# Transposing P and the inverse sums in halves of 64 rows, and at other places of the attention steps

**Profiler page.** How to read it: one execution, slowest core, us unless ns; L and a number is a source line. 1 busy time by engine, 2 the same in 40 slices (tenths; PEclk the granted TensorE clock), 3 DMA queues, 4 the chain that set the end, 5 groups by cost and what they waited for, 6 DMA issues and landing times.

```text
span 266.2 us, 4201 instructions; the slowest of 8 cores (265.6 to 266.2 us)
## 1 busy us (share of the span) xinstructions
PE 256.8 (96%) x1687; PEld 222.9 (84%) x1687; DVE 165.3 (62%) x321; ACT 128.2 (48%) x219; POOL 21.2 (8%) x23
## 2 busy tenths in 40 slices
PE   8799999999999999999999999999999999999990
PEld 7588879988889999999988888888888888888870
DVE  1578064522444566666988697686876655876574
ACT  3377736321222533543763945746646644344531
POOL 2000020000000399200000000000000000000000
PEclk9999999999999999999999999999999999999998
DMA  6999989999988966556417232220006999552004
GB/s 144 314 316 345 325 303 244 137 148 163 252 202 235 287 172 204 169 169 204 125 61 191 89 116 85 78 78 2 0 2 179 308 308 308 174 150 77 0 18 140
DMA packets 13331, 45.41 MB, mean 171 GB/s; under 512 B 1520, under 2 KB 2544, under 8 KB 13184
## 3 DMA queue, kind: packets, MB, share of 16 engines
q1 hardware_dynamic: 11952, 39.33, 48.0%
q10 hardware_dynamic: 1360, 5.82, 11.3%
HBM read 44.07 MB, written 4.22 MB: 181 GB/s over the span
## 4 chain that ended last, share of the span: by engine, by line
PE 91%; DMA 3%; issue 1%; DVE 1%; ACT 1%; SPq 0%; POOLq 0%; POOL 0%; DVEq 0%
PE ps L809 26%; PE ps L811 25%; PE ps L810 25%; PE ps L862 4%; PE ps L900 4%; DMA xt_raw<-xt 3%; PE ps L870 3%; PE ps L890 1%; PE ps L882 1%; PE ps L877 1%; PE ps L919 1%; PE ps L909 1%; PE ps L906 1%; PE ps L978 0%; DVE act_lo L519 0%
## 5 line engine op out<-in xcount | busy, mean ns | idle before, releaser
L331 ACT ACTIVATE w_hi<-w_raw 128x1024 fp32r<-128x1024 f32 x57 | 60.4, 1059 | 70.2 <-PE ps L811 65.5
L501 DVE TENSOR_TENSOR w_lo<-w_raw,w_hi 128x1024 fp32r<-128x1024 f32 x57 | 70.2, 1234 | 30.0 <-ACT w_hi L331 29.9
L809 PE MATMUL ps<-act_hi,w_hi 128*128 128x256 f32 (+2 forms) x208 | 63.0, 303 | 0.0
L810 PE MATMUL ps<-act_lo,w_hi 128*128 128x256 f32 (+2 forms) x208 | 62.9, 302 | 0.0
L811 PE MATMUL ps<-act_hi,w_lo 128*128 128x256 f32 (+2 forms) x208 | 62.6, 301 | 0.0
L809 PE MATMUL ps<-w_hi,act_hi 128*128 128x512 f32 x138 | 56.7, 411 | 1.6 <-DVE w_lo L513 1.6
L811 PE MATMUL ps<-w_hi,act_lo 128*128 128x512 f32 x138 | 54.1, 392 | 0.0
L810 PE MATMUL ps<-w_lo,act_hi 128*128 128x512 f32 x138 | 53.8, 390 | 0.0
L809 PEld LDWEIGHTS ps<-act_hi,w_hi 128*128 128x128 f32 x208 | 39.6, 191 | 1.6
L811 PEld LDWEIGHTS ps<-act_hi,w_lo 128*128 128x128 f32 x208 | 39.6, 190 | 1.4
L810 PEld LDWEIGHTS ps<-act_lo,w_hi 128*128 128x128 f32 x208 | 39.6, 191 | 1.3
(11 more groups left out here) (130 smaller groups left out, 313.1 us busy)
## 6 DMA issues: line engine op xcount, KB each, us to landing
w_raw<-w SPq DMA_DIRECT2D x57, 512.0 KB, 5.3
x_sq<-x_rows SPq DMA_DIRECT2D x6, 512.0 KB, 16.9
rel_rows<-rel_line ACTq DMA_DIRECT2D x1, 3072.0 KB, 27.0
xt_raw<-xt SPq DMA_DIRECT2D x7, 384.0 KB, 11.3
bias<-rel_rows ACTq DMA_DIRECT2D x1, 2560.0 KB, 15.6
x_rows<-x_rows SPq DMA_DIRECT2D x2, 512.0 KB, 8.2
out<-out_rows SPq DMA_DIRECT2D x4, 192.0 KB, 2.6
w_raw<-w SPq DMA_DIRECT2D x2, 256.0 KB, 5.7
```

What stands on the lines that cost most here:

```text
L331: act.activation(w_hi[:, u % SLOTS, :], w_raw[:, u % RAW_SLOTS, :], ACT.Copy).then_inc(hi_ready, 1)
L501: dve.tensor_tensor(w_lo[:, u % SLOTS, :], w_raw[:, u % RAW_SLOTS, :], as_f32(w_hi[:, u % SLOTS, :]), ALU.subtract).then_inc(lo_ready, 1)
L809: pe.matmul(out_ap, lh, rh, start=start, stop=False)
L810: pe.matmul(out_ap, lh, rl, start=False, stop=False)
```

**Timings so far.**

| | us |
|---|---|
| median of 3 runs (267.80 to 269.46) | 267.88 |
| the profiled execution | 267.99 |
| its span on the slowest core | 266.2 |
| PE busy | 256.8 (96%) |
| loads of stationary operands (beside PE) | 222.9 (84%) |
| DVE busy | 165.3 (62%) |
| ACT busy | 128.2 (48%) |

**Computes.**

```python
def hybrid_layer(x, ...):
    h = rms_norm(x, g_pre)
    qa, ka, va, za, qb, kb, vb, zb, gl = jnp.split(h @ w_in, IN_SPLITS, axis=-1)
    ya = chunked_relbias_attention(qa, ka, va, rel_bias)      # 8 heads, a band of 9 chunks of 64 keys
    yb = sliding_window_gqa_sinks(qb, kb, vb, sinks)          # 8 query heads, 2 key heads, ALiBi, sinks
    ya, yb = ya * jax.nn.silu(za), yb * jax.nn.silu(zb)
    gates = jax.nn.sigmoid(gl).reshape(b, s, 2, D_MODEL)
    merged = gates[:, :, 0] * (ya @ w_branch_a) + gates[:, :, 1] * (yb @ w_branch_b)
    return x + rms_norm(merged @ w_out, g_post)
```

**Patch.** All 15 transposes of a step are cut in two. A half takes 64 rows of the source as the stationary operand (64x128) and the matching 64x64 corner of the identity as the moving one, and writes 128x64. The upper and the lower rows go to the two banks BANK_PT, a slot of 64 columns per transposed tile. The copies behind them take the halves from both banks again: ACT's two copies take one bank each with a stride, DVE's read both banks in one instruction. The inverse sums no longer have transposes of their own behind the values; they stand first in `turn_rest`, and `share` is made in `p_turned`, ahead of the two copies. So `turn_rest` waits for `inv_ready`, and the values wait for `share` and both copies. Of softmax_args the part of branch B is split off and follows `p_turned`.

In steps 1 to 6 `turn_a` stands directly behind the scores and `turn_rest` between the two whole gate units. Steps 0 and 7 keep the order of their dense units.

```diff
             def p_turned(s):
-                for j in range(2):
-                    act.wait_ge(turn[j], s + 1)
-                    act.activation(pa[:, s % 2, j, 0:4 * P], ps[:, BANK_PT[j], :], ACT.Copy).then_inc(pt_ready[j], 1)
+                halves = pa[:, s % 2, :, 0:4 * P].rearrange("p j (x h n) -> p h j x n", h=2, n=HD)
+                act.wait_ge(turn_a_done, s + 1)
+                for h in range(2):
+                    act.activation(halves[:, h], ps[:, BANK_PT[h], :].rearrange("p (j x n) -> p j x n", j=2, n=HD),
+                                   ACT.Copy).then_inc(pt_ready[h], 1)
...
             def p_turned(s):
+                hp, t = divmod(s, TO)
                 par = s % 2
-                dve.wait_ge(turn[2], s + 1)
-                dve.tensor_copy(pa[:, par, :, 4 * P:5 * P],
-                                ps[:, BANK_PT[0], 0:2 * P].rearrange("p (j n) -> p j n", j=2)).then_inc(pt_ready[2], 1)
-                dve.wait_ge(turn[3], s + 1)
-                dve.tensor_copy(b_thirds(par), ps[:, BANK_PT[1], 0:3 * P].rearrange("p (a n) -> p a n", n=P))\
-                   .then_inc(pt_ready[3], 1)
+                both = ps[:, BANK_PT[0]:BANK_PT[1] + 1, :]
+                dve.wait_ge(turn_rest_done, s + 1)
+                dve.wait_ge(z_done, hp + 1)
+                dve.tensor_tensor(share.rearrange("p b (h n) -> p b h n", h=2), both[:, :, 0:2 * HD].rearrange("p h (b n) -> p b h n", b=2),
+                                  zT[:, hp, :, t * P:t * P + P].rearrange("p b (h n) -> p b h n", h=2), ALU.mult).then_inc(share_ready, 1)
+                dve.tensor_copy(pa[:, par, :, 4 * P:5 * P].rearrange("p j (h n) -> p j h n", h=2),
+                                both[:, :, 2 * HD:4 * HD].rearrange("p h (j n) -> p j h n", j=2)).then_inc(pt_ready[2], 1)
+                dve.tensor_copy(b_thirds(par).rearrange("p a (h n) -> p a h n", h=2),
+                                both[:, :, 4 * HD:7 * HD].rearrange("p h (a n) -> p a h n", a=3)).then_inc(pt_ready[3], 1)
 
             def y_gated(s):
-                hp, t = divmod(s, TO)
-                dve.wait_ge(inv_turned, s + 1)
-                dve.wait_ge(z_done, hp + 1)
-                dve.tensor_tensor(share[:, :, :], ps[:, BANK_PT[1], 0:Y0].rearrange("p (b n) -> p b n", b=2),
-                                  zT[:, hp, :, t * P:t * P + P], ALU.mult).then_inc(share_ready, 1)
                 dve.wait_ge(share_ready, s + 1)
                 dve.wait_ge(pv_done, s + 1)
...
                 inverse(i)
                 if i + 1 < STEPS:
-                    softmax_args(i + 1)
+                    softmax_args_a(i + 1)
                 p_turned(i)
+                if i + 1 < STEPS:
+                    softmax_args_b(i + 1)
                 split_lo(U_G + 2 * i + 3)
                 y_gated(i)
             split_lo(U_M + 2)
...
             def turn_a(s):
 
+                pe.wait_ge(exp_a, 2 * s + 2)
                 for j in range(2):
-                    pe.wait_ge(exp_a, 2 * s + j + 1)
                     for x in range(4):
-                        mm = pe.transpose(ps[:, BANK_PT[j], x * P:x * P + P], pa[:, s % 2, j, x * P:x * P + P], ident[:, :])
-                    mm.then_inc(turn[j], 1)
+                        for h in range(2):
+                            rows, slot = slice(h * HD, h * HD + HD), (4 * j + x) * HD
+                            mm = pe.transpose(ps[:, BANK_PT[h], slot:slot + HD], pa[rows, s % 2, j, x * P:x * P + P], ident[rows, rows])
+                mm.then_inc(turn_a_done, 1)
 
             def turn_rest(s):
 
                 pe.wait_ge(pt_ready[0], s + 1)
-                for j in range(2):
-                    mm = pe.transpose(ps[:, BANK_PT[0], j * P:j * P + P], pa[:, s % 2, j, 4 * P:5 * P], ident[:, :])
-                mm.then_inc(turn[2], 1)
                 pe.wait_ge(pt_ready[1], s + 1)
                 pe.wait_ge(exp_b, 2 * s + 2)
-                for x in range(3):
-                    mm = pe.transpose(ps[:, BANK_PT[1], x * P:x * P + P], b_thirds(s % 2)[:, x, :], ident[:, :])
-                mm.then_inc(turn[3], 1)
-
-            def turn_inverse(s):
-
                 pe.wait_ge(inv_ready, s + 1)
-                pe.wait_ge(pt_ready[3], s + 1)
-                for br in range(2):
-                    mm = pe.transpose(ps[:, BANK_PT[1], br * P:br * P + P],
-                                      rinv_wide[:, 2 * br:2 * br + 2, :].rearrange("p j n -> p (j n)"), ident[:, :])
-                mm.then_inc(inv_turned, 1)
+                for slot in range(2 + 2 + 3):
+                    for h in range(2):
+                        rows = slice(h * HD, h * HD + HD)
+                        if slot < 2:
+                            src = rinv_wide[rows, 2 * slot:2 * slot + 2, :].rearrange("p j n -> p (j n)")
+                        elif slot < 4:
+                            src = pa[rows, s % 2, slot - 2, 4 * P:5 * P]
+                        else:
+                            src = b_thirds(s % 2)[rows, slot - 4, :]
+                        mm = pe.transpose(ps[:, BANK_PT[h], slot * HD:slot * HD + HD], src, ident[rows, rows])
+                mm.then_inc(turn_rest_done, 1)
 
             def values_of(s):
                 hp, t = divmod(s, TO)
                 ya, yb = Y0, Y0 + P
                 pe.wait_ge(pt_ready[2], s + 1)
+                pe.wait_ge(pt_ready[3], s + 1)
+                pe.wait_ge(share_ready, s + 1)
                 for x in range(A_TILES):
                     for j in range(2):
                         pe.matmul(ps[j * HD:j * HD + HD, BANK_PT[0], ya:ya + P],
                                   v_a[:, t + x, (2 * hp + j) * HD:(2 * hp + j + 1) * HD], pa[:, s % 2, j, x * P:x * P + P],
                                   start=(x == 0), stop=(x == A_TILES - 1))
-                pe.wait_ge(pt_ready[3], s + 1)
...
                 mm.then_inc(pv_done, 1)
-                turn_inverse(s)
...
                 ua, ub = U_G + 2 * i, U_G + 2 * i + 1
                 if i < STEPS - 1:
                     scores_of(i + 1)
-                gate_part(ua, range(4))
-                if i:
-
+                if i == 0:
+                    gate_part(ua, range(4))
+                    pe.wait_ge(z_done, HP)
+                    turn_a(i)
+                    gate_part(ub, range(2))
+                    turn_rest(i)
+                    gate_part(ub, range(2, 4))
+                elif i < STEPS - 1:
                     pe.wait_ge(y_ready, i)
+                    turn_a(i)
+                    gate_part(ua, range(4))
+                    turn_rest(i)
+                    gate_part(ub, range(4))
                 else:
-                    pe.wait_ge(z_done, HP)
-                turn_a(i)
-                gate_part(ub, range(2))
-                turn_rest(i)
-                gate_part(ub, range(2, 4))
+                    gate_part(ua, range(4))
+                    pe.wait_ge(y_ready, i)
+                    turn_a(i)
+                    gate_part(ub, range(2))
+                    turn_rest(i)
+                    gate_part(ub, range(2, 4))
                 values_of(i)
```

More of the change, by code:

```diff
@@ L214, in build_program @@
         exp_a, exp_b, exp_sink = sem("exp_a"), sem("exp_b"), sem("exp_sink")
-        sum_b, inv_raw, inv_ready, inv_turned, share_ready = sem("sum_b"), sem("inv_raw"), sem("inv_ready"), sem("inv_turned"), sem("share_ready")
-        turn = [sem(f"turn{i}") for i in range(4)]
+        sum_b, inv_raw, inv_ready, share_ready = sem("sum_b"), sem("inv_raw"), sem("inv_ready"), sem("share_ready")
+        turn_a_done = sem("turn_a_done")
+        turn_rest_done = sem("turn_rest_done")
         pt_ready = [sem(f"pt_ready{i}") for i in range(4)]
@@ L564, in a_tiles, with softmax_args_a @@
                 return cols.rearrange("p (a n) -> p a n", n=P)
-            def softmax_args(s):
+            def softmax_args_a(s):
                 hp, t = divmod(s, TO)
@@ L597, in softmax_args, with softmax_args_b @@
                 dve.tensor_scalar(nmax[:, 0:2], rmax[:, 0:2], -1.0, None, ALU.mult).then_inc(nmax_a, 1)
+            def softmax_args_b(s):
+                hp, par = s // TO, s % 2
                 dve.wait_ge(biased_b, 2 * s + 2)
@@ L739, in _ @@
                     dve.wait_ge(nsink_ready, 1)
-                    softmax_args(0)
+                    softmax_args_a(0)
+                    softmax_args_b(0)
             z_scale(HP - 1)
@@ L743, in _ @@
             z_gate(HP - 1)
-            softmax_args(1)
+            softmax_args_a(1)
+            softmax_args_b(1)
             p_turned(0)
```

**Predicted.** The prediction took TensorE's own sequence as the bound: -6.12 us for halved transposes, +2.62 for added gaps and +0.2 for waits give -3.3, so 264.6 us on the median, range 263.8 to 267.2.

**Effect.** The edit saved 1.4% of the run time.

| | before | after |
|---|---|---|
| median, us | 268.01 | 265.06 |
| lowest, us | 267.80 | 264.58 |
| the profiled execution, us | 267.99 | 264.58 |
| its span, us | 266.2 | 262.8 |

The ratio of the times is 0.9861, with a 95% interval of 0.9823 to 0.9899: faster by 1.4%. Both medians contain disturbed executions, which the ratio leaves out; the medians alone give 1.1%. The two profiled executions differ by 3.41 us, their spans by 3.4, which is 1.3%.

The account below looks back on a forecast made before the run.

Parts of the forecast that it names:

- What bounds the kernel: TensorE (PE), busy 256.8 of 266.2 us: shortening its own sequence shortens the kernel, unless a wait appears in it.
- A pair of halves at 0.058: Transposes on PE: a pair takes 0.058 us instead of 0.109 whole; 120 of them save 6.12 us.
- The rival in which the halves take turns: Transposes on PE: halves do not overlap, 0.116 us a pair, nothing saved, +3.7 us, 271.5; chance 0.15.
- The added gaps, 0.14 to 0.20 each: PE, where the stationary tile changes shape: 14 more gaps, +2.62 us in all.
- No gap between scores and halves: PE behind the scores: half transposes share the scores' tile shape, so they start without a gap (bound 0.20, six times).
- the rival that denied it: Same shape does not spare the gap behind scores (+1.2), or pairs cost about 0.075 (+2.0): 265.8 to 266.6; chance 0.13.
- The waits: PE waiting for y_ready, turn_rest's inputs, share and copies: hidden, except 0.1 us each charged in steps 0 and 7.
- The 0.1 charged in step 0: Values waiting for share and copies under only six dense products: slack about nil, 0.1 us charged (bounds 0 and 0.3).
- Without the cover: Values waiting for share and both copies: without the twelve dense products each step would pay about 1.6 us.
- Swallowed behind the steps: Rival, merge behind the steps: weight loads after the last scores_read come no earlier, so 268 us; chance 0.03.
- The sum: Whole kernel: -6.12 + 2.62 + 0.2 = -3.3 us, so 264.7 profiled, 264.6 on the median.

Follow-up runs that it names:

- e3: Changed kernel with each group's upper-row halves all placed before its lower-row halves, against the kernel before: 268.55 us, ratio 1.0032.
- e4: Changed kernel with halves only behind the scores in steps 1 to 6, all other transposes whole, against the kernel before: 264.66 us, ratio 0.9892.
- e7: Changed kernel with an unused DVE reduction of about 1.1 us between the end of the values and y, against the kernel before: 268.04 us, ratio 1.0008.
- e5: Changed kernel with turn_rest of steps 1 to 6 moved behind the second gate unit, directly ahead of the values, against the kernel before: 271.74 us, ratio 1.014.

**Why the prediction was right.**

- **What bounds the kernel.** PE's own sequence. It held: the span shrank by the 3.4 that PE's steps lost, and DVE and ACT, with slightly more work than before, stayed off the path.
- **A pair of halves at 0.058**, between 0.055 and 0.116: measured 0.062. The score pairs were the right row to go by, and the size is 0.004 short, 0.48 us over 120 pairs. The rival in which the halves take turns is false; e3 shows how much hangs on the order of the instructions, since the same halves grouped by rows lose 0.54 a step.
- **The added gaps, 0.14 to 0.20 each**: 0.13 to 0.21, in a steady step 0.87 for 0.89. (Its reading of the trace of before is 0.01 off in one place: two score pairs take 0.35, not 0.34.) No gap between scores and halves, as forecast; the rival that denied it is false. The prediction did not say that the seven pairs of `turn_rest` gain nothing, but its own terms did: they save 0.36, and 0.35 of gaps takes it back, which e4 shows (0.33 each).
- **The waits.** y_ready has the slack that was worked out (0.69 for 0.7) and e7 spends it. The values have 1.6 us to spare, for 1.2 predicted, because the copies end at 6.75 after the start of the scores instead of at most 7.1 and the values start at 8.38 instead of 8.26. The 0.1 charged in step 0 was not paid; step 7's copies too end 0.25 ahead of the values. Without the cover a step pays 1.2 (e5; PE stands for 1.36 there, and the step is 1.20 longer), where the prediction put about 1.6: a number that was clearly off, but no term of the sum.
- **Swallowed behind the steps.** False: the transfers behind the last scores_read moved by the same 3.4.
- **The sum**, -3.3, is what the steps measured (-3.30), and that it fits so closely is luck: two errors of half a microsecond cancel. At 0.062 the 120 pairs save 5.64 instead of 6.12, and all the rest cost 2.34 instead of 2.82. Of that second 0.48, 0.2 is the charge for steps 0 and 7, about 0.1 the gaps of steps 1 to 5 (0.87 for 0.89), and about 0.1 the dense products there, which came 0.001 closer (0.230 instead of 0.231 on average, 24 a step); what is left was not traced. The remaining 0.1 to the profiled execution lies ahead of the steps, and is scatter. Predicted 264.6, profiled 264.58, median 265.06.

**What to carry to other kernels.**

Where TensorE is never idle, price its changes of tile shape as well as its instructions, by starts and not by busy time: here they cost 0.13 to 0.21 us each, as much as two or three pairs of halves. Cutting a 128-row transpose in two row halves paid here beside work of the same 64-row shape, between dense products hardly or not at all, and only with the halves interleaved in the program. A move that makes PE wait for DVE is free as long as enough independent products stand between; measure that cover by taking it away once.

**What the runs showed of the hardware that was not expected.**

The two halves of the rows run their own sequences of loads and products, at 0.06 us per 64-row transpose each, and by the recorded starts one may run ahead of instructions of the other that stand before it in the program (e3); grouping the rows costs a late start (0.24 us in `turn_rest`, 0.30 in `turn_a`), not the serial time. Seven whole transposes among dense products and seven pairs of halves between them cost the same 1.23 us (e4).
